# GpSimd rounding of an angle table: constant from a broadcast column instead of an immediate

**Profile.** One profiled execution on the slowest core, in us unless ns is written; L12 is line 12 of the kernel. 1 busy time (PEld: TensorE's weight loads), 2 busy tenths in 40 slices (PEclk: granted clock), 3 DMA queues, 4 the chain that ended last, 5 costly groups with the idle time before them and its releaser, 6 DMA issues.

```text
span 2134.4 us, 39617 instructions
## 1 busy us (share of the span) xinstructions
PE 2024.3 (95%) x16166; PEld 1538.0 (72%) x16166; DVE 1286.3 (60%) x1932; ACT 840.4 (39%) x1509; POOL 459.4 (22%) x400
## 2 busy tenths in 40 slices
PE   7999998899999999999899979999989999999996
PEld 6787877768885555566555648888867788888785
DVE  3366664569975677666478766888973233333344
ACT  3335543343324444444343056555535323222223
POOL 2553211320018998000011111111120000000000
PEclk9999999999999999999999989999999999999998
DMA  9222434333441122111289617999964233333221
GB/s 366 85 90 60 158 135 150 133 124 109 158 171 65 65 89 84 40 43 43 101 305 355 243 62 225 310 303 306 303 187 154 86 93 98 99 99 98 89 89 40
DMA packets 124597, 310.36 MB, mean 145 GB/s; under 512 B 12048, under 2 KB 58000, under 8 KB 118016
## 3 DMA queue, kind: packets, MB, share of 16 engines
q1 hardware_dynamic: 109952, 238.95, 34.6%
q0 software_dynamic: 9856, 49.99, 6.3%
q10 hardware_dynamic: 4608, 18.88, 2.3%
HBM read 233.45 MB, written 74.32 MB: 144 GB/s over the span
## 4 chain that ended last, share of the span: by engine, by line
PE 85%; DVE 7%; issue 4%; ACT 3%; DMA 0%; POOL 0%; SPq 0%; ACTq 0%; DVEq 0%; POOLq 0%
PE psum L517 31%; PE psum L2828 8%; PE psum L1996 7%; PE psum L3005 6%; PE psum L2586 5%; PE psum L2549 3%; PE psum L2561 3%; PE psum L1189 3%; PE psum L2637 2%; PE psum L3175 2%; PE psum L330 2%; PE psum L3125 1%; PE psum L3234 1%; PE psum L2575 1%; PE psum L2593 1%
## 5 line engine op out<-in xcount | busy, mean ns | idle before, releaser
L517 PE MATMUL psum<-split,w_split 128*128 128x512 f32 x1632 | 371.4, 389 | 0.0
L517 PEld LDWEIGHTS psum<-split,w_split 128*128 128x128 f32 x1632 | 306.3, 188 | 63.7
L499 DVE TENSOR_TENSOR w_split<-ring,w_split 128x512 fp32r<-128x512 f32 x182 | 128.9, 708 | 306.2 <-ACT w_split L494 305.8
L494 ACT ACTIVATE w_split<-ring 128x512 fp32r<-128x512 f32 x182 | 115.0, 632 | 333.2 <-PE psum L517 329.9
L2828 PE MATMUL psum<-gate,ring 128*128 128x512 f32 (+1 forms) x512 | 165.4, 486 | 1.2 <-issue 1.2
L3005 PE MATMUL psum<-h,u_w 128*128 128x256 f32 (+1 forms) x768 | 157.3, 350 | 8.3 <-DVE h L2935 5.8
L2828 PEld LDWEIGHTS psum<-gate,ring 128*128 128x128 f32 x512 | 97.2, 190 | 69.3 <-issue 62.7
L517 PE MATMUL psum<-h,w_split 128*128 128x512 f32 x552 | 133.2, 401 | 7.9 <-DVE w_split L499 7.9
L517 PE MATMUL psum<-h_split,in_w 128*128 128x512 f32 x600 | 139.0, 391 | 1.5 <-POOL in_w L506 1.5
L3005 PEld LDWEIGHTS psum<-h,u_w 128*128 128x128 f32 x768 | 118.5, 191 | 27.0 <-issue 11.6
L517 PEld LDWEIGHTS psum<-h_split,in_w 128*128 128x128 f32 x600 | 111.9, 188 | 27.2 <-ACT prev L853 2.1
(11 more groups left out here) (468 smaller groups left out, 3952.1 us busy)
## 6 DMA issues: line engine op xcount, KB each, us to landing
ring<-in_s_glu SPq DMA_DIRECT2D x64, 512.0 KB, 3.6
ring<-in_w_mod SPq DMA_DIRECT2D x48, 512.0 KB, 5.6
c_pow<-made_c_pow SPq DMA_DIRECT2D x32, 576.0 KB, 5.1
ring<-in_s_in SPq DMA_DIRECT2D x32, 512.0 KB, 6.5
made_b_pow<-area POOLq DMA_DIRECT2D x15, 1024.0 KB, 6.6
b_pow<-made_b_pow SPq DMA_DIRECT2D x15, 1024.0 KB, 10.5
ring<-in_w_in SPq DMA_DIRECT2D x25, 512.0 KB, 3.6
made_table<-table_made ACTq DMA_DIRECT2D x16, 768.0 KB, 5.4
```

The lines of the kernel that those rows point to most:

```text
L494: nc.scalar.activation(rounded(buffer(u, 0)), source(u), ACT.Copy).then_inc(act_done, 1)
L499: nc.vector.tensor_tensor(rounded(buffer(u, 1)), source(u), buffer(u, 0), ALU.subtract).then_inc(dve_done, 1)
L517: ins = nc.tensor.matmul(out, rounded(buffer(u, w)[:, ks]), values(x, k), start=(first and k == 0 and n == 0), stop=(last and k == UNIT_K ...
```

**Old kernel.**

| what | value |
|---|---|
| median of 3 runs | 2149.08 us (2148.96 to 2151.86) |
| the profiled execution's own time | 2136.08 us |
| its span | 2134.4 us |
| PE busy | 2024.3 us (95%) |
| DVE busy | 1286.3 us (60%) |
| ACT busy | 840.4 us (39%) |
| POOL busy | 459.4 us (22%) |
| chain that ended last | PE 85%, DVE 7%, issue 4%, ACT 3%, POOL 0% |

**Reference program.**

```python
lam_dt = lam * dt[:, None]
lam_bar = jnp.exp(lam_dt)
powers = jnp.exp(lam_dt[None] * jnp.arange(1, S5_CHUNK + 1, dtype=jnp.float32)[:, None, None])
...
xs = xs + powers[None] * h[:, None]
```

**Modification.** The constant is written once, at the start, into a sixth column of the `eps` buffer by a DVE memset. The two rounding operations of each of the 16 angle tiles become `tensor_tensor` operations, with that column broadcast over the whole tile as second operand, in place of `tensor_scalar` operations with an immediate. The `eps` buffer grows by one float per partition, and the buffers allocated behind it may move by as much.

```diff
-        eps = sb(memory, "eps", [5])
+        eps = sb(memory, "eps", [6])
...
-            for i, v in enumerate((LN_EPS, GN_EPS, NORM_EPS, 1e-12, math.pi / 2)):
+            for i, v in enumerate((LN_EPS, GN_EPS, NORM_EPS, 1e-12, math.pi / 2, 1.5 * 2 ** 23)):
                 nc.vector.memset(eps[:, i:i + 1], v).then_inc(dve_done, 1)
                 dve.wait_ge(dve_done, dve_count.up())
...
             nc.gpsimd.tensor_tensor(turns, steps_taken.unsqueeze(1).broadcast_to(shape),
                                     turn8[:, tile_cols(m)].unsqueeze(2).broadcast_to(shape), ALU.mult).then_inc(pool_done, 1)
             pool.wait_ge(pool_done, pool_count.up())
-            nc.gpsimd.tensor_scalar(whole, turns, MAGIC, None, ALU.add).then_inc(pool_done, 1)
+            magic = eps[:, 5:6].unsqueeze(2).broadcast_to(shape)
+            nc.gpsimd.tensor_tensor(whole, turns, magic, ALU.add).then_inc(pool_done, 1)
             pool.wait_ge(pool_done, pool_count.up())
-            nc.gpsimd.tensor_scalar(whole, whole, MAGIC, None, ALU.subtract).then_inc(pool_done, 1)
+            nc.gpsimd.tensor_tensor(whole, whole, magic, ALU.subtract).then_inc(pool_done, 1)
             pool.wait_ge(pool_done, pool_count.up())
             nc.gpsimd.tensor_tensor(turns, turns, whole, ALU.subtract).then_inc(pool_done, 1)
             pool.wait_ge(pool_done, pool_count.up())
```

**After the run.** The kernel needs nearly the same time, 0.3% more.

The changed kernel took 2152.97 us (median of 20 runs, 2147.44 to 2160.73). The kernel before, run beside it, took 2146.37 us (20 runs, 2142.07 to 2151.86). The ratio is 1.003, with a 95% interval from 1.0019 to 1.004: slower by 0.3%, some 6.6 us.

The account below looks back on a forecast made before the run. PE was taken to bound the attention heads. POOL's 19 to 31 us saving lay off the end-setting path, PE regained about 0.1 us and the memset was hidden: nothing measurable, so 2148.8 us, range 2146.0 to 2152.0.

Parts of the forecast that it names:

- the forecast 1.48 to 1.85: POOL's 32 changed operations, one dense and one broadcast operand, would take between 1.48 and 1.85 us, not 2.35 and 2.52.
- forecast 19 to 31: Exchanging the 32 operations frees 19 to 31 us of POOL; the last angle is stored at about 820 us, not 846.
- No one waits for the angles in the heads: First angle load starts at 1073.2 us, 227 us after the last store, so POOL's saving lies off the end-setting path.
- The added column and memset: The DVE memset falls at the program's start, where DVE waits for loads anyway; no measurable cost.
- PE bounds the heads once POOL is idle: In the attention heads PE is busy 155.45 of 159.65 us without POOL, and 181.51 of 187.28 us with it.
- all of POOL's presence costs about 1.0 us over seven turns: Head-loop turns take 26.75 us with POOL working and 26.61 without, so sharing with POOL costs PE about 1.0 us.
- ending POOL's work some 25 us earlier gives back 0.1 us: In the heads, the earlier end of POOL's angle work returns about 0.1 us of PE's time.
- the way to a slower kernel that the prediction named: Second operand's reads disturb DVE more, softmax steps reach PE's waits: about 2155 us; slower by over 0.2% had 7%, all causes.
- moved buffers: Later buffers may move by four bytes, slowing operations everywhere: about 2155 us; shares the 7% chance of slower by over 0.2%.

**Why the prediction was wrong.**

**What was right.** The changed operations take 1.59 us, inside the forecast 1.48 to 1.85, and free 26.9 us of POOL (forecast 19 to 31). No one waits for the angles in the heads: the last store starts at 830.9 us and the first load at 1083.8. The added column and memset cost nothing measurable: alone they took 2147.07 us against 2145.95, ratio 1.0007 (0.9994 to 1.0021). PE bounds the heads once POOL is idle, at 26.6 us a turn in both kernels.

**The step that failed.** The prediction read "all of POOL's presence costs about 1.0 us over seven turns", concluded that ending POOL's work some 25 us earlier gives back 0.1 us, and forecast 2148.8 us. The 1.0 us was measured rightly, but it was taken as a price by time, for POOL beside DVE as such. It is a price by the kind of operation, and the change exchanged the cheap kind for the dear one. With the immediate, 35 of DVE's operations that read only SBUF began under a rounding operation and were 0.15 us longer on average; with the column 18 did and were 0.88 us longer, of the 1.06 us that POOL's operation had left. The trace before had the sign in it: 29 DVE operations that began under the tensor_tensor operations that POOL already did were 0.37 us longer, of 0.54 us left. So DVE's same 226 operations in seven head turns were busy 146.25 us in place of 132.30, though POOL was busy 21.7 us less, and the seven turns took 190.66 us in place of 187.28.

**The main cause.** POOL's tensor_tensor operations hold DVE's operations up in the attention heads until they end, the softmax's normalisations among them. What DVE does next comes late, and PE, which sets the time there, waits for it: PE's idle time in the seven turns grew from 5.8 to 8.9 us. With POOL's two operations exchanged alone and the start of the program left as it was, the kernel took 2154.05 us against 2145.95, ratio 1.0039 (1.0026 to 1.0052). With the new add four times it took 2158.59 us (1.0064), with the old add four times 2145.66 us (1.0). This is the way to a slower kernel that the prediction named, that the second operand's reads disturb DVE more than now so that softmax steps reach PE's waits, at about 2155 us; slower had a chance of 7%, for this and for moved buffers, and the column alone speaks against the buffers.

**What the Trainium skill says of it.** The page "SBUF — State Buffer", section "Who interferes with whom", gives DVE and GpSimd one shared pair of ports. A DVE operation in one of its 2-port modes, which a tensor_scalar can enter, and one with two inputs in SBUF contend for it with a GpSimd operation that reads SBUF, and for the 2-port modes the page says: "Whoever issues first gets the shared pair for the whole instruction"; the other one blocks. For POOL's tensor_tensor this case's rows agree: normalisations of 0.35 us took 1.45 and 1.31 us and ended 0.14 us behind the POOL operation over which they had begun. For DVE's reductions out of PSUM the same section expects no contention, and they show none: 957 ns on average for 128x768 in the stage with POOL at work, before and after. For POOL's tensor_scalar with an immediate the rows differ from it: normalisations that began with 1.29 us of one left took their 0.62 us and ended before it. By the page's rule alone, old and new operations would have cost alike by their time, and the measurement decides against that.

**What was not settled.** In the traces the stretch with POOL's angle work is longer by 3.7 us in the changed kernel and by 6.3 us with the operations exchanged alone, against 6.6 and 8.1 us in the medians. The rest, 2 to 3 us, is no larger than single executions differ, and no place was found for it. How DVE's delay reaches PE is open, too: DVE's longer operations may use up the slack that it has in a head turn, or single holds of operations for which PE waits may do it. With three of DVE's large operations a head turn cut to an eighth, the changed kernel took 2153.02 us, no less than without the cut, which speaks against the slack. But the kernel before with the same cut took 2150.32 us, so the difference fell from 6.6 to 2.7 us, and in the four head turns where the cut acted fully the changed kernel was no slower (108.2 against 109.0 us, in one execution of each), which speaks for it. Why the kernel before got slower by the cut, from 2145.1 to 2150.32 us, was not found.

**What to carry to other kernels.**

An operation moved or changed on POOL is to be priced by what it does to DVE beside it, not only by its own time: here 27 us less POOL work cost 6.6 us. In the trace before, look separately, for each kind of POOL operation, at how long the DVE operations were that began under it; a mean over the stage mixes cheap and dear kinds. Where DVE works on the path of PE, a slower POOL operation that lets DVE through can be better than a faster one that holds it, as it was here.

**What the runs showed of the hardware.**

- POOL's tensor_tensor with one dense and one broadcast operand took 1.47 us at best for 128x768 float32; its tensor_scalar with an immediate, which reads less, took 2.13 us at best. Here the operation with fewer operands is the slower one.
- The faster one holds DVE's SBUF operations of more than one element a partition until its end (0.88 us longer on average, of 1.06 us left), and they then still need most of their own time: 256 elements ended 0.15 us behind it, 768 elements 0.42 us, products of 1152 elements 1.21 us. The slower one lets them run at nearly their own time (0.15 us longer on average). DVE operations of one element a partition took their 0.15 us under either.
- A DVE operation out of PSUM isn't held by either: 128x768 reductions took 957 ns throughout.
- Executions that start with the same program differ in the first block by more than the whole effect: in four kernels whose start is that of before, the same run of 156 matmuls began at 407.17, 410.56, 415.78 and 417.84 us. The granted clock goes with it. From 200 us to that run it was 0.98 in the mean for the 407.17 and 0.93 for the 415.78, a mean of 1.00 and 0.50 (the levels of 2.4 and 1.2 GHz), and the matmuls kept PE busy for 180.4 and 189.4 us.
